# Moving the K-cache products of the decode tokens beside the prompt's projection

## The diff under test

`project_qku` and `project_v` become `project_all`. It keeps xh and xl for two chunks of 512 tokens at a time: it works on chunks 0 and 1 for q, k and u, then on v for chunks 0 to 3, then on chunks 2 and 3 for u, q and k. The q, k and u weights are loaded and split twice, and those of v once for each chunk. The gain is multiplied into the weights by ScalarE rather than into x. The decode tokens' queries are computed first and stored, and each is read back spread over 128 partitions. The page pairs of K then stream through a ring of 6: four of five products are made by GpSimd and one by VectorE, in place, and VectorE sums them all. The sums go to DRAM (`zs`), and attention loads them at the start of a round. The tables of the SSM, which stood beside v, are made between the last column tiles.

```diff
+    W = [(x, i, (0, 1)) for i in range(QT) for x in "qku"]
+    W += [("v", kk, (c,)) for c in range(NCH) for kk in range(QT)]
+    W += [(x, i, (2, 3)) for i in range(QT) for x in "uqk"]
+    share = [2 if W[n][0] != "v" else 1 for n in range(NW)]
+    for n in range(V0 + QT, V0 + 3 * QT):
+        share[n] = 0.4
+    for n in range(NW - 7, NW):
+        share[n] = 0.6 if n < NW - 1 else 0
+    K_UNTIL = [round(NPAIR * sum(share[:n + 1]) / sum(share)) for n in range(NW)]
+    k_steps = lambda n: range(K_UNTIL[n - 1] if n else 0, K_UNTIL[n])
+    on_dve = lambda k: k % 5 == 2
...
+            def load_k(k):
...
+                if k >= KR:
+                    sp.wait_ge(k_summed, k - KR + 1)
+                for j, page in enumerate(ids[::-1]):
+                    sp.dma_start(Kr[:, k % KR, j, :], cache_k[bass.ds(page, 1)].rearrange("o s c -> s (o c)")).then_inc(k_loaded[k % KR], 16)
...
+            def multiply(k):
+                b = k // PPS
+                pool.wait_ge(q_loaded[b % 2], 16 * (b // 2 + 1))
+                pool.wait_ge(k_loaded[k % KR], 32 * (k // KR + 1))
+                pool.tensor_tensor(Kr[:, k % KR], Kr[:, k % KR], q_wide[:, b % 2, None, :].to_broadcast([P, 2, AW]), ALU.mult
+                                   ).then_inc(k_pool, 1)
...
+            for n in range(NW):
+                if n >= 1:
+                    low_w(n + 2)
+                steps = list(k_steps(n))
...
+                for at, k in enumerate(steps):
+                    if on_dve(k):
+                        multiply(k)
+                    total(k)
...
+            for n in range(NW):
+                x, i, cs = W[n]
+                q = n % WS
+                pe.wait_ge(w_lo, n + 1)
...
@@ attention, VectorE @@
-                            tt(pr, Kr[:, kk % KSLOTS], q_wide[:, None, :].to_broadcast([P, PP, AW]), ALU.mult
-                               ).then_inc(k_used, 1)
-                            dve.wait_ge(k_used, b * NKK + kk + 1)
...
-                            dve.tensor_reduce(z_s[:, :, kk * PP:(kk + 1) * PP].rearrange("p h r -> p r h"),
-                                              prod[:, kk % 2, :].rearrange("p (k h d) -> p k h d", k=PP, h=H), AX.X, ALU.add
-                                              ).then_inc(k_summed, 1)
@@ attention, SyncE @@
+                    sp.dma_start(z_s[:].rearrange("p h r -> p (h r)"), A["zs"][bass.ds(b, 1)].rearrange("o p z -> p (o z)")
+                                 ).then_inc(z_loaded, 16)
```

More of the change, by code:

```diff
@@ L79, in rsqrt_mean @@
     return pool.tensor_tensor(out, out, mhalf, ALU.pow)
-def stage_project(nc, A, keep, later):
[L84 to L89, removed]
-    return pre
[L93 to L225, removed]
-                        o, n = chunk(tc)
-                        act.wait_ge(chunk_ready, i * 15 + first + tc + 1)
-                        act.activation(sb[:, o:o + n], bank[:, tc, 0:n], ACT.Copy, scale=scale).then_inc(qk_evac, 1)
-                    act.wait_ge(qk_evac, i * 10 + first + PER)
-                    act.dma_start(dram[bass.ds(i * P, P), :], sb[:, :]).then_inc(stored, 16)
[L232 to L237, removed]
-                    act.wait_ge(k_turned, i * 5)
-                    out_copy("k", k_sb, i, PER, k_stored, A["kT"], 1.0)
-                    if not last:
-                        act.wait_ge(w_used, i * 3 + 2)
-                        split("k", i + 1)
-                    act.wait_ge(u_evac, (i + 1) * PER)
-                    act.dma_start(A["uT"][bass.ds(i * P, P), :], qu_sb[:]).then_inc(u_stored, 16)
-                    if not last:
-                        act.wait_ge(w_used, i * 3 + 3)
-                        split("u", i + 1)
-                with act.Fori(0, QT - 1) as i:
-                    column_tile(i, False)
-                column_tile(QT - 1, True)
-            @block.vector
-            def _(dve):
-                def norm(s, n, tile):
-                    dve.wait_ge(rms_ready, tile + 1)
-                    dve.tensor_scalar(xt[0:n, s, :], xt[0:n, s, :], rms[0:n, s, :], None, ALU.mult).then_inc(normed, 1)
-                def gain(s, n, tile, place):
-                    dve.wait_ge(turned, tile + 1)
-                    src = bank[:, 2 * s:2 * s + 2, :].rearrange("p b (j t) -> p (b j) t", t=P)[:, :, 0:n]
-                    dve.tensor_tensor(xg[:, place, :, 0:n], src, gT[:, :, None].to_broadcast([P, KD, n]), ALU.mult
-                                      ).then_inc(gained, 1)
-                def low(place, n, tile, cols):
-                    dve.wait_ge(x_hi, tile + 1)
-                    dve.tensor_tensor(xl[:, :, cols], xg[:, place, :, 0:n], xh[:, :, cols].bitcast(F32), ALU.subtract
-                                      ).then_inc(x_lo, 1)
-                def split(x, i):
-                    dve.wait_ge(w_hi[x], i + 1)
-                    dve.tensor_tensor(wl[x][:], w[x][:], wh[x][:].bitcast(F32), ALU.subtract).then_inc(w_lo[x], 1)
-                norm(0, NS, 0)
-                dve.wait_ge(g_loaded, 16)
-                gain(0, NS, 0, 1)
-                low(1, NS, 0, slice(T, NT))
-                for x in "qku":
-                    split(x, 0)
-                with dve.Fori(0, ROUNDS) as i:
-                    for s in range(XS):
-                        norm(s, P, i * XS + s + 1)
-                    for s in range(XS):
-                        dve.wait_ge(x_lo, i * XS + s)
-                        gain(s, P, i * XS + s + 1, s % 2)
-                        if s:
-                            low((s - 1) % 2, P, i * XS + s, bass.ds((i * XS + s - 1) * P, P))
-                    low(1, P, i * XS + XS, bass.ds((i * XS + XS - 1) * P, P))
-                u3 = qu_sb[:, 0:T].rearrange("p (t k) -> p t k", t=L)
-                def column_tile(i, last):
-                    if not last:
-                        split("q", i + 1)
-                        split("k", i + 1)
-                    dve.wait_ge(q_stored, i * 16 + 16)
-                    for tc in range(PER):
-                        o, n = chunk(tc)
-                        dve.wait_ge(chunk_ready, i * 15 + 2 * PER + tc + 1)
-                        if tc < NCH:
-                            dve.tensor_copy(u3[:, :, tc * (CH // L):(tc + 1) * (CH // L)],
-                                            bank[:, tc, :].rearrange("p (k t) -> p t k", t=L)).then_inc(u_evac, 1)
-                        else:
-                            dve.tensor_copy(qu_sb[:, o:o + n], bank[:, tc, 0:n]).then_inc(u_evac, 1)
-                    dve.wait_ge(ktok_stored, i * 32)
-                    for b in range(4):
-                        dve.wait_ge(k_turned, i * 5 + b + 1)
-                        dve.tensor_copy(ktok[:, 4 * b:4 * b + 4, :],
-                                        bank[:, 5 + b % 2, :].rearrange("p (n c) -> p n c", c=P)).then_inc(k_copied, 1)
-                    dve.wait_ge(k_turned, i * 5 + 5)
-                    dve.tensor_copy(kstok, bank[0:NS, 7, 0:P]).then_inc(k_copied, 1)
-                    if not last:
-                        split("u", i + 1)
-                with dve.Fori(0, QT - 1) as i:
-                    column_tile(i, False)
-                column_tile(QT - 1, True)
-            @block.tensor
-            def _(pe):
-                pe.wait_ge(consts, 4)
-                def turn(s, n, tile):
-                    pe.wait_ge(normed, tile + 1)
-                    for j in range(KD):
-                        last = pe.transpose(bank[:, 2 * s + j // 4, (j % 4) * P:(j % 4) * P + n],
-                                            xt[0:n, s, j * P:(j + 1) * P], ident[0:n, 0:n])
-                    last.then_inc(turned, 1)
-                turn(0, NS, 0)
-                pe.wait_ge(gained, 1)
-                for s in range(XS):
-                    turn(s, P, s + 1)
-                with pe.Fori(1, ROUNDS) as i:
-                    for s in range(XS):
-                        pe.wait_ge(gained, i * XS + s - 2)
-                        turn(s, P, i * XS + s + 1)
-                pe.wait_ge(x_lo, NTILES)
-                def product(x, tc, out):
-                    o, n = chunk(tc)
-                    for k in range(KD):
-                        for z, (a, t) in enumerate(((wh, xh), (wh, xl), (wl, xh))):
-                            last = pe.matmul(out[:, 0:n], a[x][:, k, :], t[:, k, o:o + n],
-                                             start=(k == 0 and z == 0), stop=(k == KD - 1 and z == 2))
-                    last.then_inc(chunk_ready, 1)
-                    return last
-                with pe.Fori(0, QT) as i:
-                    for n, x in enumerate("qku"):
-                        pe.wait_ge(w_lo[x], i + 1)
-                        for tc in range(PER):
-                            if n == 0:
-                                pe.wait_ge(u_evac, i * PER)
-                            else:
-                                pe.wait_ge(qk_evac, i * 10 + (n - 1) * PER + tc + 1)
```

(286 more changed lines are left out.)

503 lines of the change are left out of this document (370 added, 133 removed).

## What the kernel has to compute

```python
xn = rmsnorm(x, g_pre_mix); q, k, v, u = split(xn @ w_in)       # 1024 -> 4 x 512
att = stick_breaking(q, k, v, bias)                             # 8 heads of 64; decode tokens: over cache pages
#   z = q k^T / 8 + bias;  w = exp(log_sigmoid(z) + sum over later keys of log_sigmoid(-z));  att = w v
ssm = glu(gelu(s5(u)))
x = x + rmsnorm(concat(rmsnorm(att), rmsnorm(ssm)) @ w_out)
x = x + rmsnorm(conv_ffn(rmsnorm(x)))                           # width 2816
```

## The kernel as it stood

| what | us |
|---|---|
| median of three runs | 3667.43 |
| the profiled execution | 3657.3 (its span) |
| TensorE matmuls busy | 3331.6 (91%) |
| VectorE busy | 2037.5 (56%) |
| ScalarE busy | 1403.8 (38%) |
| GpSimd busy | 642.5 (18%) |
| last V rows of the projection copied | 520 |
| attention: first table load to last copy | 692 to 1761 |

### One profiled run, no edit

How to read it: one execution, slowest core, us unless ns; L and a number is a source line. 1 busy time by engine, 2 the same in 40 slices (tenths; PEclk the granted TensorE clock), 3 DMA queues, 4 the chain that set the end, 5 groups by cost and what they waited for, 6 DMA issues and landing times. The chain is left out here.

```text
span 3657.3 us, 48855 instructions
## 1 busy us (share of the span) xinstructions
PE 3331.6 (91%) x14901; PEld 2298.8 (63%) x14901; DVE 2037.5 (56%) x2832; ACT 1403.8 (38%) x2214; POOL 642.5 (18%) x725
## 2 busy tenths in 40 slices
PE   4999894599999999999789899999999999999998
PEld 3888772334443344344568677787778777877777
DVE  5110248799889889897435455425552555245542
ACT  4110110356665665564323344324442444223331
POOL 1000026354434444443011100000000000000000
PEclk7999997799999999999789999999999999999999
DMA  4121234498889889896554443433343333443433
GB/s 127 64 75 46 81 63 51 114 293 254 282 276 300 278 279 305 271 306 221 172 161 146 121 122 94 128 119 104 92 124 124 103 93 105 143 127 116 124 110 116
DMA packets 487647, 569.74 MB, mean 156 GB/s; under 512 B 64807, under 2 KB 308615, under 8 KB 485320
## 3 DMA queue, kind: packets, MB, share of 16 engines
q1 hardware_dynamic: 482950, 549.81, 48.9%
q10 hardware_dynamic: 4328, 17.05, 1.2%
q0 software_dynamic: 176, 0.56, 0.0%
HBM read 506.91 MB, written 59.30 MB: 155 GB/s over the span
## 5 line engine op out<-in xcount | busy, mean ns | idle before, releaser
L2200 PE MATMUL ffn_bank<-ffn_xh,ffn_wh 128*128 128x512 f32 x1408 | 557.1, 396 | 17.1 <-DVE ffn_wl L2414 16.7
L2200 PE MATMUL ffn_bank<-ffn_xh,ffn_wl 128*128 128x512 f32 x1408 | 548.7, 390 | 1.4 <-issue 1.4
L2200 PE MATMUL ffn_bank<-ffn_xl,ffn_wh 128*128 128x512 f32 x1408 | 549.2, 390 | 0.0
L1218 POOL TENSOR_TENSOR att_S<-att_S,att_X 128x512 f32<-128x512 f32 (+3 forms) x256 | 346.9, 1355 | 283.3 <-PE att_bank L1501 220.7
L1401 DVE TENSOR_TENSOR att_prod<-att_Kr,att_q_wide 128x1024 f32<-128x1024 f32 x256 | 325.3, 1271 | 8.8 <-DMA att_Kr<-in_cache_k_dram 4.4
L1496 PE MATMUL att_bank<-att_X,att_negtri 128*128 128x512 f32 (+3 forms) x640 | 299.3, 550 | 29.5 <-DVE att_X L1372 29.0
L2200 PEld LDWEIGHTS ffn_bank<-ffn_xh,ffn_wh 128*128 128x128 f32 x1408 | 264.7, 188 | 93.0 <-DVE ffn_wl L2414 29.8
L1406 DVE TENSOR_REDUCE att_z_s<-att_prod 128x16 f32<-128x1024 f32 x256 | 313.3, 1224 | 8.8
L2200 PEld LDWEIGHTS ffn_bank<-ffn_xh,ffn_wl 128*128 128x128 f32 x1408 | 264.7, 188 | 58.2 <-issue 2.3
L2200 PEld LDWEIGHTS ffn_bank<-ffn_xl,ffn_wh 128*128 128x128 f32 x1408 | 264.9, 188 | 52.4
L2418 DVE TENSOR_TENSOR ffn_wdl<-ffn_wdf,ffn_wdh 128x1024 fp32r<-128x1024 f32 x88 | 107.5, 1226 | 328.0 <-ACT ffn_wdh L2324 327.9
(11 more groups left out here) (377 smaller groups left out, 5906.7 us busy)
## 6 DMA issues: line engine op xcount, KB each, us to landing
att_Kr<-in_cache_k_dram SPq DMA_DIRECT2D x512, 256.0 KB, 3.8
att_Vr<-in_cache_v_dram SPq DMA_DIRECT2D x512, 256.0 KB, 3.8
ffn_wdf<-in_w_down_dram SPq DMA_DIRECT2D x108, 512.0 KB, 3.7
ffn_stage<-in_w_gate_dram SPq DMA_DIRECT2D x89, 512.0 KB, 3.9
ffn_stage<-in_w_up_dram SPq DMA_DIRECT2D x88, 512.0 KB, 4.7
qku_work<-in_x_prompt_dram SPq DMA_DIRECT2D x16, 512.0 KB
att_qf<-qT_dram SPq DMA_DIRECT2D x64, 128.0 KB, 3.7
att_kf<-kT_dram SPq DMA_DIRECT2D x64, 128.0 KB, 3.6
```

Of the source, the lines that this page charges most:

```text
L1218: pool.tensor_tensor(new[:, r:], old[:, r:], x[:, r:], ALU.add).then_inc(s_part, 1)
L2200: mm = pe.matmul(bank[:, first + f % 2, :], w[:, j, k, :], x[:, k, :], start=(k == 0 and n == 0), stop=(k == KD - 1 and n == 2))
```

## Measured

Change in run time: +10.3%.

The changed kernel takes 4043.89 us (4040.79 to 4052.97), against 3666.22 us before: a ratio of 1.1034, 95% interval 1.1018 to 1.105. It is slower by 378 us, where 104 were forecast. The profiled execution has a span of 4039.1 us.

The account below looks back on a forecast made before the run. The prediction took TensorE to bound attention, and GpSimd's products with VectorE's sums and splits to pace the projection: 3667 + 150 (projection) - 45 (attention) = 3772 us, given as 3770, range 3695 to 3850.

Parts of the forecast that it names:

- the projection would end near 670 instead of 520 us, +150: Projection: GpSimd's products, VectorE's sums and weight splits hold TensorE to their pace, so it ends near 670 us: +150.
- the weight splits stand behind the sums in VectorE's list: Projection: the weight splits come after the K sums in VectorE's order, so TensorE is held to that pace.
- GpSimd's products at 2.3 to 3.3 us each: Projection: 205 K products on GpSimd at 2.3 to 3.3 us each, 480 to 670 us, more where bunched.
- The DMA engines near 600 us: Projection: K pages (436 us), its own transfers (some 120 us) and 14 MB more weights need near 600 us of DMA.
- The 308 GB/s of an attention stretch: Projection: rate used to price 134 MB of K pages, 436 us for the pages alone.
- Working on half of the tokens at a time lets the prompt's products start some 30 us sooner: Start of the projection: halving the tokens lets the products begin some 30 us sooner, after a 75 us start before.
- Attention giving back 45 us: Attention: 45 us back from waits for VectorE, ends of rounds and K loads no longer crowding V loads; TensorE stays full.

## Afterwards

### Why the prediction missed

The main cause of the measured 378 us: in the projection the K page work and the weights wait for each other. SyncE, which issues all these loads, issued each weight load behind the page loads of its step, and these waited until VectorE's sums had freed their buffers; VectorE's next sums stood behind the split of those weights into high and low parts. In front of each of the 40 splits VectorE stood idle for over 9 us on average. With only the weight load issued ahead of the page loads the kernel took 3798.2 us instead of 4043.9, and VectorE's idle time before the splits fell from 367 to 27 us.

- Direction: slower was forecast and measured. The size was wrong: 3770 us with a range of 3695 to 3850 against 4044.
- The step that failed was that the projection would end near 670 instead of 520 us, +150. It ended at 945, +425. The prediction added up each engine's work and let the longest sum set the pace; the engines' sums were about right (GpSimd's products took 495 us in the range of 480 to 670), but no engine was full. It saw that the weight splits stand behind the sums in VectorE's list. It did not follow the loop round: the next sums stand behind the splits too, and the list of loads puts the weights last. With the weight loads ahead of the page loads the projection ended at 700 us, near the 670 of the estimate.
- GpSimd's products at 2.3 to 3.3 us each: right, 2.44 us as made and 2.68 us with the weight loads ahead. With the loads in that order they are what paces the projection: with half of GpSimd's product work left out as well the kernel took 76 us less (VectorE's product and split became shorter with it, 1360 instead of 2247 ns and 1320 instead of 1910, and what each engine brought was not separated); with nearly half of the pages left out instead, 14 us less.
- The DMA engines near 600 us: right as a sum (a mean share of 0.63 over 945 us is 595 us; with the weight loads ahead 0.84 over 700 us is 588), but not what bound it. The 308 GB/s of an attention stretch, taken as their pace, were no ceiling: with the weight loads ahead and half of GpSimd's products left out, a stretch of the projection moved 371 GB/s.
- Working on half of the tokens at a time lets the prompt's products start some 30 us sooner: right. The first one starts at 50.5 us instead of 79.5. With no K page work at all the projection ended about 25 us before the old 520, though its weights are loaded more than once.
- Attention giving back 45 us: right in direction and near in size, 58 us (1070 to 1012 us long). TensorE was nearly full there before; VectorE, relieved, now waits 519 us ahead of its softplus, and TensorE's wait in front of the matmuls on that softplus fell from 29.5 to 1.3 us. That is 28 of the 58; where the other 30 come from was not shown.

In sum: +425 in the projection and -58 in attention make 367 of the 378 us. Of the loss, 246 us are the order of two loads; of the 132 us then left, 76 go with half of GpSimd's products. Without any K work the changed kernel takes 3589.3 us, so the most that moving it could have brought, had the projection hidden it all, was 77 us.

### What to carry to other kernels

When work is put beside a stage with room, follow the lists of the engines that both share, the one that issues the loads too: a prefetch that stands behind loads paced by a ring is no prefetch, and if the ring's consumer then waits for that prefetch, every step pays its whole latency. When after a change no engine is full, look for the wait that goes round in a circle, and mend the order before touching sizes. And before moving work off a busy engine, see whether another is as busy beside it: that one bounds what can be won.

### What the runs showed of the hardware

VectorE and GpSimd slow each other only in some instructions. In the kernel with the weight loads ahead, where GpSimd was busy 95 of 100 us in the stretches from 100 to 300 us, VectorE's product of two SBUF tiles took 2247 ns and its split, which reads two as well, 1910 ns, against 1405 and 1383 ns in the change as made; with no K work at all the split took 1225 ns. The sum, which reads one tile, took 1216 and 1215 ns. GpSimd's product went from 2439 to 2684 ns. It is not the DMA traffic: with nearly half of the pages left out the stretch of 100 to 200 us moved 198 instead of 306 GB/s, and VectorE's product and split still took 2165 and 2146 ns; with half of GpSimd's products left out it moved 371 GB/s, and they took 1360 and 1320 ns. By the Trainium skill, SBUF — State Buffer, section "Who interferes with whom", a VectorE instruction with two SBUF inputs contends with a GpSimd instruction that reads SBUF, and one with at most one SBUF input, outside its two-port modes, does not. The trace agrees on both counts.
